# Thirty-two filling products taken out of TensorE's program: first recurrence, first output projection, root mean square norms and head norms

### What is the reference?

```python
def first_block(x, c, ctx, ...):
    hx = modulate(rmsnorm(x, norm1_g), sh1, sc1)
    mix = token_mixers(hx, ...)            # gated delta rule and SSD, both directions
    x = x + g1 * (mix @ w_out)             # first output projection
    x = x + g2 * conv_glu(modulate(rmsnorm(x, norm2_g), sh2, sc2), ...)
    return rmsnorm(x, final_norm_g)

def second_block(x, ...):
    for l in range(2):
        h = rwkv7_time_mix(x) if l == 0 else diff_attention(x)
        x = layer_norm(ALPHA * x + h)
        x = layer_norm(ALPHA * x + square(relu(x @ w1)) @ w2)
    return x
```

### What does the change do?

All calls of `keep_busy` are taken out, and the function with them. Every other instruction stands as it stood, on all engines.

```diff
-def keep_busy(pe, g, bank, cols):
-
-    pe.matmul(bank[:, 0:cols], g.c.ident, g.c.scan[:, 0:cols], start=True, stop=True)
...
-                def idle_bank(it, cols):
-                    if it < 2:
-                        keep_busy(pe, g, g.banks[6], cols)
-
-                idle_bank(0, SEQ)
-                idle_bank(0, SEQ)
                 segments(0)
                 for it in range(NC + 2):
                     a, b, c, use = it, it - 1, it - 2, 6 * it
                     ssd(use)
-                    idle_bank(it, 256)
...
 def rms_pe(g, pe, s, inv):
-    for _ in range(2):
-        keep_busy(pe, g, g.banks[3], SEQ)
     pe.wait_ge(s.inv, 1)
     quarter_spread(pe, g, g.banks[6], inv).then_inc(s.inv_all, 1)
-    for _ in range(2):
-        keep_busy(pe, g, g.banks[3], SEQ)
...
                 turn(0)
                 turn(1)
-                keep_busy(pe, g, g.banks[0], SEQ)
                 for i in (2, 3):
                     pe.wait_ge(s.taken, i - 1)
                     turn(i)
                     add_sums(i - 2)
-                keep_busy(pe, g, g.banks[0], SEQ)
                 add_sums(2)
                 add_sums(3)
-                keep_busy(pe, g, g.banks[0], SEQ)
-                keep_busy(pe, g, g.banks[0], SEQ)
                 pe.wait_ge(s.inv, 1)
...
     quarter_spread(pe, g, g.banks[6], inv).then_inc(s.inv_all, 1)
-    for _ in range(2):
-        keep_busy(pe, g, g.banks[3], SEQ)
```

### What does the profiler show before the change?

The page is one execution under the profiler, slowest core; times in us unless marked ns, Lnnn a source line. Parts: engine busy times, 40 slices in busy tenths (PEclk is TensorE's granted clock), DMA queues, the critical chain, the costliest instruction groups (busy, mean ns, idle before and its releaser), DMA issues. The chain is left out here.

```text
span 2665.0 us, 46918 instructions
## 1 busy us (share of the span) xinstructions
PE 2544.7 (95%) x20626; PEld 1979.5 (74%) x20626; DVE 1278.1 (48%) x2078; ACT 511.0 (19%) x1028; POOL 576.0 (22%) x373
## 2 busy tenths in 40 slices
PE   7999988989999999999999999999999989999998
PEld 4655578855888887765888468888878754888886
DVE  1213245554899954633676454442242474445233
ACT  2322123221111101012564110000010272000001
POOL 0000055610000000301222033344333101344332
PEclk9999999999999999999999999999999999999999
DMA  8113100021222123121000012222222101122210
GB/s 368 64 63 127 64 34 3 3 96 64 95 71 87 68 87 131 48 95 37 31 4 4 33 64 95 82 77 95 95 81 95 64 1 64 67 91 95 94 65 32
DMA packets 17515, 195.33 MB, mean 73 GB/s; under 512 B 1913, under 2 KB 3065, under 8 KB 5409
## 3 DMA queue, kind: packets, MB, share of 16 engines
q1 hardware_dynamic: 17312, 192.34, 19.3%
HBM read 190.22 MB, written 2.12 MB: 72 GB/s over the span
## 5 line engine op out<-in xcount | busy, mean ns | idle before, releaser
L3555 PE MATMUL psum<-arena,weight_ring 128*128 128x256 f32 x3072 | 672.9, 380 | 2.9 <-ACT arena L3445 2.9
L3555 PEld LDWEIGHTS psum<-arena,weight_ring 128*128 128x128 f32 x3072 | 583.9, 190 | 86.5 <-ACT arena L3445 5.3
L1942 PE MATMUL psum<-arena,weight_ring 128*128 128x256 f32 x1584 | 346.4, 379 | 1.0 <-ACT arena L1662 1.0
L1942 PEld LDWEIGHTS psum<-arena,weight_ring 128*128 128x128 f32 x1584 | 300.5, 190 | 43.8 <-issue 2.0
L3654 POOL TENSOR_TENSOR weight_ring<-arena,weight_ring 128x1024 f32<-128x1024 f32 x32 | 79.3, 2479 | 381.9 <-PE psum L3555 381.9
L564 PE MATMUL psum<-arena,weight_ring 128*128 128x512 f32 (+1 forms) x416 | 160.4, 544 | 0.0
L3644 POOL TENSOR_TENSOR arena<-weight_ring 128x1024 f32<-128x1024 f32 x32 | 75.2, 2349 | 278.0 <-POOLq L3338 248.6
L564 PEld LDWEIGHTS psum<-arena,weight_ring 128*128 128x128 f32 x416 | 78.2, 190 | 74.6 <-issue 72.1
L3677 ACT ACTIVATE arena<-psum 128x512 f32<-128x512 f32 (+1 forms) x24 | 12.6, 524 | 622.6 <-PE psum L3555 622.6
L2116 DVE SCALAR_TENSOR_TENSOR arena<-arena,vecs_sb 128x441 f32<-128x441 f32 (+2 forms) x176 | 122.2, 695 | 6.4 <-ACT arena L2031 0.9
L3555 PE MATMUL psum<-arena 128*128 128x256 f32 x512 | 115.9, 379 | 0.0
(11 more groups left out here) (502 smaller groups left out, 4017.5 us busy)
## 6 DMA issues: line engine op xcount, KB each, us to landing
weight_ring<-in_mlp_up SPq DMA_DIRECT2D x16, 2048.0 KB, 7.9
weight_ring<-in_mlp_down SPq DMA_DIRECT2D x16, 2048.0 KB, 7.9
weight_ring<-in_ada SPq DMA_DIRECT2D x12, 2048.0 KB, 13.4
weight_ring<-in_gate_up SPq DMA_DIRECT2D x11, 2048.0 KB, 8.1
weight_ring<-in_w_in SPq DMA_DIRECT2D x5, 2048.0 KB, 8.1
weight_ring<-in_w_o SPq DMA_DIRECT2D x4, 2048.0 KB, 8.0
weight_ring<-in_w_kv SPq DMA_DIRECT2D x4, 2048.0 KB, 8.0
weight_ring<-in_down_a SPq DMA_DIRECT2D x4, 1536.0 KB, 6.4
```

What stands on the lines that cost most here:

```text
L1942: mm = pe.matmul(g.banks[i][:, pair * half:(pair + 1) * half], left[:, j, pair * P:(pair + 1) * P], right(j), start=first and j == 0, stop ...
L3555: mm = pe.matmul(g.banks[i][:, pair * HALF:(pair + 1) * HALF], left[:, j, pair * P:(pair + 1) * P], right(j), start=first and j == 0, stop ...
```

### How long did it take before?

| | |
|---|---|
| median of 3 runs | 2666.51 us (2664.14 to 2668.03) |
| the profiled execution's own time | 2666.86 us |
| its span, first to last instruction | 2665.0 us |
| mean granted clock of TensorE | 0.991 |
| busy: PE, PEld | 2544.7 us, 1979.5 us |
| busy: DVE, ACT, POOL | 1278.1 us, 511.0 us, 576.0 us |
| instructions on PE | 20626 |

### What was predicted before the run?

TensorE, busy for 95% of the span, was taken to bound the kernel. Terms of 5.2 + 3.4 + 0.5 + 0.8 = +9.9 us on 2666.86 us gave 2676.8 us, range 2668 to 2686 us.

### Did it help?

The kernel now needs 0.60% more time.

The changed kernel took **2684.85 us** in the median of four runs (2683.25 to 2686.59), the kernel before on the same chip 2666.75 us (four runs, 2664.14 to 2668.03). The ratio is 1.0060 with a 95% interval of 1.0045 to 1.0075: slower by 12 to 20 us. The profiled execution took 2686.12 us, of which the span is 2684.3, 19.3 us more than in the profile before. The forecast said 2676.8 us and a range of 2668 to 2686. So the sign is right and the time lies at the range's upper end, 8 us above the number.

A forecast was written before the change was run, and what follows sets the result against it.

The forecast's parts named there:

- The step that failed: Whole kernel: only PE's instruction count changes, no wait moves, so all effects are PE time given back or clock lost.
- if the time moves in a stage that had no filler: Sign that the forecast is wrong: time changes in a stage from which no filling product was taken.
- The norms: Feed-forward and RWKV projection norms: dense streams begin at half speed, 2.6 us each, +5.2 us; ends 0 and 3.5 each.
- The heads: Layer norm heads: first already falls, 0; two others newly fall, 2 x 1.7 = +3.4 us; last has no product behind.
- The output projection: Output projection: -0.4 us from an earlier transposition, +0.9 for a slower spread, +0.5 us; ends -0.4 and +1.8.
- The first recurrence: First recurrence: four fillers in the way give back 1.8 us, one low stretch costs 2.6, +0.8 us; ends -4.5 and +3.5.
- The signs: Whole kernel: PE's busy time lower by some 25 us, mean granted clock down from 0.991 by about half a hundredth.
- only long silences lower the clock: Rival: small groups hold the clock; second norm pays 2.6, output projection 0.5, recurrence 0.8; 2670.8 us, chance 0.20.
- The falls last: Rival: each dense stream pays the long fall, all spreads slow, recurrence hit twice; 20.1 us, 2687 us, chance 0.13.
- C: Experiments' theory: low stretches come and go from run to run; the loss outside the filler places is chance.

The follow-up runs named there:

- recurrence's out: Only the first recurrence's twelve filling products taken out, against the kernel before; 2674.68 us against 2664.52, ratio 1.0035.
- output projection's out: Only the output projection's four filling products taken out, against the kernel before; 2670.66 us, ratio 1.0022.
- norms' out: Only the eight filling products of the two root mean square norms taken out, against the kernel before; 2675.80 us, ratio 1.0037.
- 40 / 16 / 32 / 56 products more: All fillers kept, 40, 16, 32 or 56 products of one by two columns added ahead of the output projection's wait, against the kernel before; 1.0022, 1.0001, 1.0024, 1.0012.
- heads' out: Only the eight filling products of the four layer norm heads taken out, against the kernel before; 2670.92 us, ratio 1.0024.
- all 2 columns wide: All 32 filling products kept but 2 columns wide in place of 256 or 512, against the kernel before; 2677.37 us against 2667.87, ratio 1.0033.
- sixteen 2 columns wide: The first recurrence's twelve and output projection's four fillers made 2 columns wide, others kept, against the kernel before; 2670.46 us against 2667.18, ratio 1.0019.
- change with 24 products: The changed kernel plus 24 products of one by two columns ahead of the output projection's wait, against the kernel before; 2675.85 us against 2668.09, ratio 1.0027.
- 64 products more: All fillers kept, 64 products of one by two columns added ahead of the output projection's wait, against the kernel before; 2665.46 us against 2667.18, ratio 0.9993.

### Why the prediction came out as it did

The stages of the runs side by side, us against the kernel before, with the instructions by which the RWKV stage's code is moved (blocks of 256 left out) and the sum of the pauses of over 0.4 us in the RWKV recurrence (1.4 us in the kernel before):

| kernel | code moved | two norms | last two heads | RWKV recurrence | its pauses | ratio |
|---|---|---|---|---|---|---|
| the change | -96 | +2.1, +1.5 | +2.5, +2.5 | +7.0 | 3.9 | 1.0060 |
| recurrence's out | -48 | 0, 0 | 0, 0 | +9.1 | 6.6 | 1.0035 |
| output projection's out | -16 | 0, +1.7 | 0, 0 | +3.4 | 4.5 | 1.0022 |
| norms' out | -32 | +1.7, +3.0 | 0, +0.9 | +5.2 | 5.7 | 1.0037 |
| 40 / 16 / 32 / 56 products more | -96 / +64 / +128 / -32 | 0, 0 | 0, 0 | +7.6 / +5.0 / +9.1 / +4.8 | 3.0 / 3.8 / 7.0 / 6.0 | 1.0022 / 1.0001 / 1.0024 / 1.0012 |
| heads' out | 0 | 0, 0 | +1.4, +2.6 | +1.8 | 1.4 | 1.0024 |
| all 2 columns wide | 0 | +1.9, +1.5 | +2.6, +2.6 | -1.3 | 1.1 | 1.0033 |
| sixteen 2 columns wide | 0 | 0, 0 | 0, 0 | +0.4 | 1.7 | 1.0019 |
| change with 24 products | 0 | +2.1, +1.5 | +2.6, +2.6 | -0.3 | 2.0 | 1.0027 |
| 64 products more | 0 | 0, 0 | +1.7, 0 | -0.5 | 1.1 | 0.9993 |

**The step that failed** is the opening of the part on the change: "No engine but PE has an instruction more or less, and no wait is added or moved", with its consequence that all that follows is "either PE time given back or clock lost". Fewer instructions also move every later one against the blocks in which they are loaded. The sum has no term for that, and it is worth some 6 to 9 us: 1.0022 by the moved code alone is 6 us, and the 1.0060 of the change less the 1.0027 with the code put back is 9. The prediction named the sign itself: wrong "if the time moves in a stage that had no filler". It did. That the time still lies within the range is in part luck: the range's upper end was set for longer falls of the clock, not for moved code. And that the filler places gave 9.8 us for 9.9 is luck too, since the norms came 1.6 us under their term and the heads 1.2 us over theirs.

*The norms*: right in mechanism. Both pay in every kernel without full-width fillers there, and with them only once in the nine others (+1.7). The size was 2.1 and 1.5 us, not 2.6 each: the second spread still runs at full clock, since the fall comes behind it, and much of the second norm's low stretch passes while PE waits 3.97 us for VectorE.

*The heads*: the first costs nothing against the profile before, as the prediction has it, since it fell there as well. That fall was chance of the execution that the prediction read: of the nine other kernels with full-width fillers at the heads, seven run the first head 1.7 us faster than that profile, and the four kernels without them run it 1.3 to 2.5 us slower than those seven. So the first head pays, too, in most executions. The other two cost 2.5 us each, not 1.7: the low stretch is 6.8 us long, not 4, and covers the whole of the twelve instructions.

*The output projection*: +0.7 for +0.5. The spread is nearly twice as long (2.07 us for 1.16), as the prediction has it:

```profile
583.53 2.07 PE L1814 MATMUL psum<-arena,consts_sb 128*128 128x128 f32 x8 [5.45 <-DVE arena L1776]
```

*The first recurrence*: +0.9 for +0.8 in the change's own profile, but -1.1 to +2.5 over the kernels that lost these fillers or their columns, by which falls an execution has. The sixteen at 2 columns say that this term and the last were too small together, 2.7 to 7.5 us for 1.3. They don't add up cleanly with the rest: 7.2 us for all 32 (4.8 to 9.9, the change with its code put back) leaves less for norms and heads than the 8.6 us that their stages show. The intervals leave that open.

*The signs*: PE's busy time did not fall by some 25 us but by 0.3, since a low clock lengthens what remains, and the mean clock fell by 0.013, not 0.005. Both figures left out the low stretches in stages without fillers (13.7 us in the RWKV recurrence, 3.4 before) and how long those at the recurrence and the output projection may be, here 10.2 and 17.1 us in windows of the changed kernel:

```profile
338.50:348.70 10.20, 7.69 (x79) 6.90 (x80) 2.31 (x4) 1.19 (x2) 6.08 (x6) 0.50 0.24 101
...
574.00:591.10 17.10, 10.28 (x53) 5.51 (x52) 8.51 (x17) 7.25 (x31) 0.00 (x0) 0.50 0.90 366
```

*The rivals*: "only long silences lower the clock" is out. In the first norm PE's longest waits are 2.01 and 1.80 us, at the last two heads the longest is 1.72 us and those behind it are about half a microsecond, with products between them, and these places fall in every kernel without fillers. The Trainium skill's advice against long idle gaps ("TensorE: Matmul & The Clock Gate", section "Why this matters for your kernels") would have spared them; measured, the first norm and the last two heads pay 1.4 to 2.6 us each. "The falls last" gave 2687 us and comes closest to the measured time, but not by its reason: a norm pays 1.5 to 3.0 us in the kernels without its fillers, not 3.5, and the change with its code put back loses 0.27%, 7.2 us, less than the forecast's 9.9.

What is left of the change's profile, +1.4 ahead of 334 us, +3.3 at the RWKV projections' end and -2.3 in attention, stands in stages without fillers. The falls there (294.1, 1185.0 and 1195.2 in the change; 2111.1 before) come and go between executions: the projections' end moves by -1.7 to +1.6 us in the other kernels. C is right for these; they come to +2.4 us together.

### What carries over to other kernels?

A filler on TensorE is worth keeping where the engine does little between dense streams, even if no single wait is long: here 32 products held off about 7 to 9 us. Before an edit that removes or adds instructions on an engine is judged, its copy with the instruction count put back (products of two columns inside a wait) should run as well: here about half of the loss was the code's new place against the blocks of 256 instructions, which any other edit ahead could give or take. And effects that are measured one part at a time need not add: each of three parts paid a price for moved code, 3.4 to 9.1 us, where all together paid 7.0.

### What did the runs show of the hardware?

In the RWKV recurrence PE pauses at steps of 256 instructions where it runs through small products fast, and each of the 51 pauses of over 0.4 us ends 1.20 to 1.58 us after a 16 KB transfer of instructions has landed: 0.4 to 1.3 us long in most places, 1.06 to 3.28 us where the block's load fell into a 2 MB weight transfer. In the kernel before, the block that makes the change's longest pause (the 74th transfer of the instruction queue in both) was loaded from 1264.5 to 1265.5 us, ahead of PE's 0.71 us wait for VectorE, so nothing in that trace warned of it but the "issue" entries of other pauses. Products of 128 weights and 2 columns, 64 instructions of some 0.25 us, don't hold the clock: every place fell as with no product at all. And one kernel's executions differ by more than was expected from three runs: the kernel before lay between 2660.13 and 2676.65 us in 32 runs on one chip.
